# Narrow matmul rounds of a hybrid decoder step: prefix state, cache values, decay sums and GLA outputs regrouped

**Profile.** How to read it: one execution, slowest core, us unless ns; L and a number is a source line. 1 busy time by engine, 2 the same in 40 slices (tenths; PEclk the granted TensorE clock), 3 DMA queues, 4 the chain that set the end, 5 groups by cost and what they waited for, 6 DMA issues and landing times.

```text
span 805.2 us, 10257 instructions; the slowest of 8 cores (799.7 to 805.2 us)
## 1 busy us (share of the span) xinstructions
PE 784.8 (97%) x4403; PEld 558.9 (69%) x4403; DVE 486.4 (60%) x391; ACT 424.8 (53%) x378; POOL 31.2 (4%) x49
## 2 busy tenths in 40 slices
PE   6899999998999999999999999999999999999995
PEld 6899989886888878875425566666666666666663
DVE  4772434424423434411256888888888888888886
ACT  5822233413425316222228667777777777767765
POOL 0020000011000010100201000000000000000001
PEclk9999999999999999999999999999999999999998
DMA  8864456357342446989999999999999999999993
GB/s 261 299 196 161 156 171 186 128 185 217 104 178 82 165 153 217 324 314 339 304 325 322 345 346 344 340 331 348 348 339 330 346 344 341 334 343 346 340 339 101
DMA packets 35377, 215.19 MB, mean 267 GB/s; under 512 B 5043, under 2 KB 5622, under 8 KB 16244
## 3 DMA queue, kind: packets, MB, share of 16 engines
q1 hardware_dynamic: 32964, 204.56, 75.1%
q0 software_dynamic: 2224, 9.70, 4.0%
q10 hardware_dynamic: 144, 0.27, 0.1%
HBM read 212.75 MB, written 1.78 MB: 266 GB/s over the span
## 4 chain that ended last, share of the span: by engine, by line
PE 84%; DMA 8%; ACT 3%; DVE 2%; SPq 1%; issue 1%; POOL 0%; DVEq 0%; ACTq 0%
PE psum L625 22%; PE psum L627 21%; PE psum L626 21%; PE psum L691 6%; DMA w_raw_low_place<-in_w_down 4%; PE psum L633 4%; DMA general<-in_cache_kT 2%; DMA general<-in_xT 2%; PE psum L640 2%; PE psum L661 2%; PE psum L1193 1%; DVE w_split_places L598 1%; ACT w_split_places L593 1%; PE psum L900 1%; PE psum L970 1%; SPq L586 1%
## 5 line engine op out<-in xcount | busy, mean ns | idle before, releaser
L598 DVE TENSOR_TENSOR w_lo_in<-w_raw,w_hi_in 128x1536 fp32r<-128x1536 f32 (+4 forms) x59 | 93.8, 1597 | 152.9 <-ACT w_hi_in L593 152.4
L593 ACT ACTIVATE w_hi_in<-w_raw 128x1536 fp32r<-128x1536 f32 (+4 forms) x59 | 78.7, 1342 | 131.9 <-PE psum L627 58.9
L625 PE MATMUL psum<-w_hi_in,inputs_split 128*128 128x384 f32 (+4 forms) x432 | 148.1, 343 | 0.1
L626 PE MATMUL psum<-w_hi_in,inputs_split 128*128 128x384 f32 (+4 forms) x432 | 144.9, 335 | 0.0
L627 PE MATMUL psum<-w_lo_in,inputs_split 128*128 128x384 f32 (+4 forms) x432 | 144.8, 336 | 0.0
L625 PEld LDWEIGHTS psum<-w_hi_in,inputs_split 128*128 128x128 f32 (+2 forms) x432 | 76.6, 177 | 18.7 <-issue 15.6
L625 PE MATMUL psum<-w_split_places,h_high_part 128*72 128x512 f32 x220 | 86.7, 394 | 0.1
L627 PE MATMUL psum<-w_split_places,h_high_part 128*72 128x512 f32 x220 | 86.7, 394 | 0.0
L626 PE MATMUL psum<-w_split_places,h_low_part 128*72 128x512 f32 x220 | 86.4, 393 | 0.0
L626 PEld LDWEIGHTS psum<-w_hi_in,inputs_split 128*128 128x128 f32 (+2 forms) x432 | 76.7, 177 | 2.9
L627 PEld LDWEIGHTS psum<-w_lo_in,inputs_split 128*128 128x128 f32 (+2 forms) x432 | 76.5, 177 | 3.0
(11 more groups left out here) (309 smaller groups left out, 1192.7 us busy)
## 6 DMA issues: line engine op xcount, KB each, us to landing
w_raw<-in_w SPq DMA_DIRECT2D x45, 768.0 KB, 6.9
general<-in_w_gate SPq DMA_DIRECT2D x12, 1024.0 KB, 20.7
general<-in_w_up SPq DMA_DIRECT2D x12, 1024.0 KB, 23.4
general<-in_w_down SPq DMA_DIRECT2D x9, 1024.0 KB, 26.7
w_raw<-in_w_down SPq DMA_DIRECT2D x7, 1024.0 KB, 26.9
w_raw_high_place<-in_w_gate SPq DMA_DIRECT2D x6, 1024.0 KB, 19.9
w_raw_low_place<-in_w_gate SPq DMA_DIRECT2D x6, 1024.0 KB, 17.4
w_raw_high_place<-in_w_down SPq DMA_DIRECT2D x6, 1024.0 KB, 27.8
```

The costliest lines, as they stand in the source:

```text
L593: act.activation(w_hi[split_slot(i)][:, x], raw[raw_slot(i)][:, x], ACT.Copy).then_inc(whi_done, 1)
L598: dve.tensor_tensor(w_lo[split_slot(i)][:, x], raw[raw_slot(i)][:, x], w_hi[split_slot(i)][:, x].bitcast(F32), ALU.subtract).then_inc(wlo_ ...
L625: pe.matmul(out, a_hi_, b_hi_, start=first, stop=False, skip_group_check=True)
L626: pe.matmul(out, a_lo_, b_hi_, start=False, stop=False, skip_group_check=True)
```

**Starting point.**

| what | before |
|---|---|
| time, median of 3 | 808.74 us (808.66 to 810.2) |
| the profiled execution's own time | 807.23 us |
| its span, slowest core (all: 799.7 to 805.2) | 805.2 us |
| TensorE matmul busy | 784.8 us (97%) |
| VectorE, ScalarE busy | 486.4, 424.8 us |
| chain that ended last | PE 84%, DMA 8%, ACT 3%, DVE 2% |
| of it, the transfer `w_raw_low_place<-in_w_down` | 4% |
| output products (L633, L640) in the chain | 4%, 2% |
| DMA share, GB/s, 450 to 750 us | 0.99 to 1.01, 338 to 346 |

**Task.**

```python
# attention of new tokens over cached rows (6 heads x 128)
s = jnp.einsum('bthd,btjhd->bthj', q, kg) * (Dh ** -0.5)
p = jnp.exp(s - m); den = jnp.sum(p, -1, keepdims=True)
o = jnp.einsum('bthj,btjhd->bthd', p, vg) / den
...
# GLA, 4 heads, DK = 96, DV = 192, chunks of 32 tokens
def step(S, inp):
    qc, kc, vc, gc = inp
    b = jnp.cumsum(gc, axis=2)
    qe = qc * jnp.exp(b)
    ke = kc * jnp.exp(-b)
    A = jnp.where(tril, jnp.einsum('bhid,bhjd->bhij', qe, ke), 0.0)
    o = jnp.einsum('bhij,bhjv->bhiv', A, vc) + jnp.einsum('bhid,bhdv->bhiv', qe, S)
    bl = b[:, :, -1:, :]
    S = jnp.exp(bl)[:, :, 0, :, None] * S + jnp.einsum('bhjd,bhjv->bhdv', kc * jnp.exp(bl - b), vc)
    return S, o
...
x = x + jnp.einsum('btm,md->btd', mix, w_o)
f = jax.nn.silu(h2 @ w_ffn_gate) * (h2 @ w_ffn_up)
x = x + f @ w_ffn_down
```

**Change tried.** Two tiles of cache values are taken together: four heads of the first tile, four of the second, then the remaining two heads of both in the four row groups at once; the outputs of heads 4 and 5 are then the sum of two row groups. The prefix state computes heads 0 to 2 in 64 and 32 output rows, and head 3 in three pieces of 32 in the rows above them. The sums over the later tiles are now one row each, copied by ScalarE over row 0 of the decays, with a first row of ones in the triangular matrix. Chunk products 1 and 2 alternate by head, and the GLA output products run by head instead of by chunk.

```diff
--- before.py
+++ after.py
@@ -134,6 +134,7 @@
 
     col("ident")[:] = np.eye(P)
     col("after")[:] = np.tril(np.ones((P, P)), -1) / GATE_NORM
+    col("after")[0, :] = 1.0
     col("sixteenth")[:] = 1 / GATE_NORM
     for r in range(MINE):
         for c in range(MINE):
@@ -726,8 +727,7 @@
             return psum[0:MINE, 4 + h // 2, DV * (h % 2):DV * (h % 2) + DV]
 
 
-        dec_out = cring[0:DEC, 1, :]
-        QUAD_AT = [P * (j + min(j, HA - 4)) for j in range(4)]
+        dec_out = cring[0:DEC, 0:2, :].rearrange("p a b -> p (a b)")[:, 2 * DA - 8 * P:2 * DA]
         dec_turned = psum[:, 4, 2 * P:2 * P + HA * DEC].rearrange("p (h t) -> p h t", h=HA)
 
         OWN_T = [(PRE, MINE)]
@@ -806,7 +806,7 @@
                     pool.wait_ge(c_used, (c - 4) // NG * NG + NG)
                 pool.dma_start(key_pieces[c % 4], cache_kT[c % HA // NG + HG * (c % NG), c // HA]).then_inc(c_in[c % 4], 16)
             for t in range(RT):
-                pool.wait_ge(c_used, 2 * HA + t - 1 if t >= 2 else (2 * HA - 4 + t) // NG * NG + NG)
+                pool.wait_ge(c_used, 2 * HA + t // 2 * 2 if t >= 2 else (2 * HA - 4 + t) // NG * NG + NG)
                 pool.dma_start(cring[:, t % 2, :], cache_v[t]).then_inc(c_in[t % 2], 16)
 
             pool.wait_ge(do_t, 1)
@@ -957,32 +957,45 @@
                 pe.wait_ge(own_ev, 2)
                 pe.transpose(psum[0:DEC, 3, 0:DROWS], p_d[0:DROWS, PIECE:PIECE + DEC], ident[0:DROWS, 0:DROWS]).then_inc(d_t, 1)
 
+            def decode_value(t, h, quad):
+                v = cring[:, t % 2, :] if t < RT else vt[0:DEC, 4, :]
+                r0, b = 32 * quad, P * (h // 4)
+                return pe.matmul(psum[r0:r0 + DEC, 4, b:b + P], pTd[0:P if t < RT else DEC, t, DEC * h:DEC * h + DEC],
+                                 v[:, P * h:P * h + P], start=t == 0 and h < 4, stop=t == RT, skip_group_check=True)
+
             def decode_values(t):
 
                 if t == 0:
                     pe.wait_ge(d_c, 9)
                     pe.wait_ge(ga_T, 5)
-                if t < RT:
-                    pe.wait_ge(c_in[t % 2], 16 * (HA // 2 + t // 2) + 16)
-                v = cring[:, t % 2, :] if t < RT else vt[0:DEC, 4, :]
+                for u in (t, t + 1):
+                    pe.wait_ge(c_in[u % 2], 16 * (HA // 2 + u // 2) + 16)
+                    for h in range(4):
+                        decode_value(u, h, h)
+                for quad in range(4):
+                    mm = decode_value(t + quad // 2, 4 + quad % 2, quad)
+                mm.then_inc(c_used, 2)
+
+            def decode_values_new():
                 for h in range(HA):
-                    r0, b = 32 * (h % 4), P * (h // 4)
-                    mm = pe.matmul(psum[r0:r0 + DEC, 4, b:b + P], pTd[0:P if t < RT else DEC, t, DEC * h:DEC * h + DEC],
-                                   v[:, P * h:P * h + P], start=t == 0 and h < 4, stop=t == RT, skip_group_check=True)
-                mm.then_inc(c_used if t < RT else d_o, 1)
+                    mm = decode_value(RT, h, h % 4)
+                mm.then_inc(d_o, 1)
 
             def decode_out_turn():
 
                 pe.wait_ge(do_c, 4)
-                for h in range(HA):
-                    a = QUAD_AT[h % 4] + P * (h // 4)
-                    mm = pe.transpose(psum[:, 4, 2 * P + DEC * h:2 * P + DEC * h + DEC], dec_out[:, a:a + P], ident[0:DEC, 0:DEC])
+                for h in range(4):
+                    pe.transpose(psum[:, 4, 2 * P + DEC * h:2 * P + DEC * h + DEC], dec_out[:, 2 * P * h:2 * P * h + P], ident[0:DEC, 0:DEC])
+                for h in (4, 5):
+                    for quad in (h - 4, h - 2):
+                        a = 2 * P * quad + P
+                        mm = pe.matmul(psum[:, 4, 2 * P + DEC * h:2 * P + DEC * h + DEC], dec_out[:, a:a + P], ident[0:DEC, 0:DEC],
+                                       start=quad < 2, stop=quad >= 2, skip_group_check=True)
                 mm.then_inc(do_t, 1)
 
-            def values(*ts, more=None):
+            def values(t, more=None):
                 def run():
-                    for t in ts:
-                        decode_values(t)
+                    decode_values(t)
                     if more:
                         more()
                 return run
@@ -1081,34 +1094,35 @@
                           start=True, stop=True).then_inc(z_mm, 1)
 
             by_tokens(pe, "vc0", 0, TILES, ALL, GLA_FREE(kc_ev, 3), {2: decode_turn, 4: gate_turn})
-            by_tokens(pe, "vc0", 1, TILES, ALL, None, {1: values(0, 1, more=u_turn), 3: values(2, 3)})
+            by_tokens(pe, "vc0", 1, TILES, ALL, None, {1: values(0, more=u_turn), 3: values(2)})
             gates(0)
             gates(1)
-            by_tokens(pe, "vc0", 2, TILES, ALL, None, {1: values(4, 5, more=pool_maps), 3: values(6, 7)})
+            by_tokens(pe, "vc0", 2, TILES, ALL, None, {1: values(4, more=pool_maps), 3: values(6)})
             gates(2)
             gates(3)
-            by_tokens(pe, "vc0", 3, TILES, ALL, None, {1: values(8, 9), 2: values(RT), 3: lambda: gates(4)})
+            by_tokens(pe, "vc0", 3, TILES, ALL, None, {1: values(8), 2: decode_values_new, 3: lambda: gates(4)})
             decode_out_turn()
 
-            def suffix_sums(t, bank):
-
-                if t < 2:
-                    pe.wait_ge(ls_done, 3 - t)
-                n = PRE_ROWS[t]
-                mm = pe.matmul(psum[0:n, bank, 0:CK], C("after", n)[:, 0:n], gg[0:n, t, :], start=True, stop=t == 3)
-                if t < 3:
+            def later_sums():
+                pe.wait_ge(ls_done, 3)
+                for t in range(3):
                     rows = PRE_ROWS[3] if t == 2 else P
                     rest = (later[:, 1], later[:, 0], gg[:, 3])[t]
-                    mm = pe.matmul(psum[0:n, bank, 0:CK], C("sixteenth", rows)[:, 0:n], rest[0:rows], start=False, stop=True)
+                    mm = pe.matmul(psum[32 * t:32 * t + 1, 4, 0:CK], C("sixteenth", rows)[:, 0:1], rest[0:rows], start=True, stop=True)
                 mm.then_inc(e_mm, 1)
 
+            def suffix_sums(t, bank):
+
+                n = PRE_ROWS[t]
+                pe.matmul(psum[0:n, bank, 0:CK], C("after", n)[:, 0:n], gg[0:n, t, :], start=True, stop=True).then_inc(e_mm, 1)
+
             def next_sums(t, bank):
-                pe.wait_ge(e_ev, t - 1)
+                pe.wait_ge(e_ev, 4 + t - 1)
                 suffix_sums(t, bank)
 
             def own_sums():
 
-                pe.wait_ge(e_ev, 4)
+                pe.wait_ge(e_ev, 8)
                 pe.matmul(psum[0:MINE, 4, 0:CK], C("upto_own", MINE), gg[0:MINE, 4, :], start=True, stop=True)
                 pe.matmul(psum[0:MINE, 5, 0:CK], C("after_own", MINE), gg[0:MINE, 4, :], start=True, stop=True).then_inc(b_mm, 1)
 
@@ -1135,11 +1149,9 @@
             def head(bank, h):
                 return psum[:, bank + h // 2, DV * (h % 2):DV * (h % 2) + DV]
 
-            def chunk_products(c, bank):
+            def chunk_product(c, bank, h):
                 r = slice(CHUNK * c, min(CHUNK * c + CHUNK, MINE))
-                for h in range(HC):
-                    mm = pe.matmul(head(bank, h)[0:DK], kd[r, DK * h:DK * h + DK], vc[r, 4, DV * h:DV * h + DV], start=True, stop=True)
-                mm.then_inc(s_mm, 1)
+                return pe.matmul(head(bank, h)[0:DK], kd[r, DK * h:DK * h + DK], vc[r, 4, DV * h:DV * h + DV], start=True, stop=True)
 
             def o_chunks(*ks):
 
@@ -1189,18 +1201,22 @@
 
                 pe.wait_ge(kp_done, t + 1)
                 n = PRE_ROWS[t]
-                for h in range(HC):
-                    mm = pe.matmul(head(6, h)[0:DK], kc[0:n, t, DK * h:DK * h + DK], vc[0:n, t, DV * h:DV * h + DV],
-                                   start=t == 0 and h % 2 == 0, stop=t == 3, skip_group_check=True)
+                for h in range(HC - 1):
+                    for a, b, of in ((0, 64, h), (64, DK, h), (DK, P, HC - 1)):
+                        k0 = DK * h + a if of == h else DK * of + 32 * h
+                        mm = pe.matmul(head(6, h)[a:b], kc[0:n, t, k0:k0 + b - a], vc[0:n, t, DV * of:DV * of + DV],
+                                       start=t == 0 and h % 2 == 0, stop=t == 3, skip_group_check=True)
                 if t == 3:
                     mm.then_inc(s_mm, 1)
 
             pe.wait_ge(vc_ev, 8)
             o_chunks(0)
-            o_chunks(1)
             pe.wait_ge(g_done, 3)
             pe.wait_ge(a_done, 2)
             pe.wait_ge(z_ev, 5)
+            later_sums()
+            o_chunks(1)
+            pe.wait_ge(e_ev, 4)
             suffix_sums(0, 5)
             suffix_sums(1, 4)
             o_chunks(2)
@@ -1223,12 +1239,17 @@
             for h in range(HC):
                 mm = pe.matmul(psum[0:MINE, 3, MINE * h:MINE * h + MINE], qkT[0:DK, 1, h, :], qkT[0:DK, 0, h, :], start=True, stop=True)
             mm.then_inc(am_mm, 1)
-            chunk_products(0, 4)
+            for h in range(HC):
+                mm = chunk_product(0, 4, h)
```

(38 more changed lines are left out.)

**Predicted.** The prediction took the weight stream, not TensorE alone, to set the end: of about 6 us saved on TensorE it kept 1.2 (cache values), 1.8 (DMA gaps closed) and perhaps 0.4 behind, about 3.4, giving 805.4 us, range 802.8 to 808.3.

**Outcome.** Change in run time: +0.53%.

| what | before | after |
|---|---|---|
| time, median | 808.74 us | 813.87 us |
| ratio to the kernel before, 95% interval | | 1.0053 (1.0036 to 1.0071) |
| the profiled execution's own time | 807.23 us | 815.68 us |
| its span, slowest core | 805.2 us | 813.5 us |
| spans of all cores | 799.7 to 805.2 us | 805.6 to 813.5 us |

The change makes the kernel slower by 0.53%. The two profiled executions lie 8.4 us apart, more than the medians (5.1 us), because the profile before is on the short side of its kernel's runs and the one after is the longest of its five; what follows is therefore read from stretches, on all cores.

The account below looks back on a forecast made before the run.

Parts of the forecast that it names:

- Three rounds save 0.37 each, 1.5 in all: Prefix products on TensorE: a tile takes 1.47 us in four rounds; three rounds save 0.37 each, 1.5 us in all.
- strongest way to the other side: Column groups of unequal width do not run side by side: 3.3 us a tile, 7.3 us more on TensorE, 810.8 us.
- The sums of the later tiles: TensorE: three ones-products (2.1 us) go, against about 0.7 for three one-row sums side by side, saving 1.4 us.
- ScalarE's four copies: Four new small ScalarE copies were to lie under the output-projection chunk between them (2.8 us).
- Chunk products (0.7): TensorE: chunks 1 and 2 side by side in 1.47 us instead of 2.20, saving 0.7.
- GLA outputs by head (1.3): TensorE: GLA outputs by head take about 1.4 us instead of 2.76, saving 1.3.
- The cache values, forecast at 1.2 us: TensorE: two tiles in three rounds, about 0.74 us instead of 0.98; five pairs save 1.2, before the stream is dense.
- the end is set by when the weight stream is through: Kernel end: set by the weight stream, not TensorE alone; of the later 5 us, some 1.8 close DMA gaps around 390 to 405 us.
- the 3.4 us that the prediction gave: Whole kernel: what the end keeps of about 6 us saved on TensorE, about 3.4 us.

**Why the prediction was wrong.**

The main cause first. The changed kernel computes the prefix state in pieces of 64, 32 and 32 output rows, and TensorE does not run pieces of different width side by side: at each change between 64 and 32 wide it finishes what it has and starts again, at about 0.14 us, so a head takes two rounds and two changes where one round was meant. A tile takes 2.75 us instead of 1.47, the four tiles 10.99 instead of 5.88. With the old prefix state put back and all else changed, the kernel took 808.4 us against 809.9 (ratio 0.9973, against 1.0053 for the whole change); with the new prefix state alone it took 815.5 (1.0066). With pieces all 32 wide, a third more products, a tile took 1.11 us and the kernel 807.6 against 810.4 (0.9970).

The trace agrees with the Trainium skill, TensorEngine Tiling (Array Packing), section Key Properties: "Changing tiling mode (not just tile) drains the TensorE"; its section Available Configurations lists 128x64 and 128x32 as two such modes. The 0.14 us is measured here.

Point by point:

- "Three rounds save 0.37 each, 1.5 in all" for the prefix state was the step that failed. It counted column groups and not their widths. In place of 1.5 us saved it was 5.1 us lost (5.88 to 10.99). The prediction named unequal widths as its strongest way to the other side, with 7.3 us more and 810.8 us. The mechanism priced there was not quite the one at work: nine products one by one would be 3.3 us a tile, whereas the two 32 wide pieces of a head do run together. By the prediction's own terms that case makes 811.4 us, 7.3 us more and 4.6 less for the other parts, and not 810.8. What that sum lacked was the weight stream behind it, below.
- The sums of the later tiles were to save 1.4 us and saved 0.8: the products before added up to 5.26 us (0.84, 0.65, 0.65, 0.65, 0.84, 0.84, 0.79), after to 4.48 (1.36, 1.49, 0.84, 0.79). The three one-row sums took 1.36 us and not 0.7: the third runs over 64 input rows and the first two over 128, and its weights were loaded only 0.74 us after theirs. TensorE stops in the same way between a tile of 128 and one of 64 input rows in the kernel with one width, so this is the likely cause; the sums were not measured with equal rows. ScalarE's four copies were hidden, as said.

```profile
360.38 0.09 PEld L1111 LDWEIGHTS psum<-general,tab 128*1 128x1 f32 x2 [0.34 <-issue]
361.12 0.08 PEld L1111 LDWEIGHTS psum<-general,tab 64*1 64x1 f32 x2 [0.65 <-issue]
```

- The turning of the decode outputs has eight products in place of six and took 1.09 us (0.20 and 0.89) in place of 0.32. That was not in the sum. From the last cache product to the first prefix product TensorE needed 62.6 us before and 62.7 after: these 0.8 us and those of the sums cancel.
- Chunk products (0.7) and GLA outputs by head (1.3) came as forecast: 2.20 to 1.47 and 2.76 to 1.42 us.
- The cache values, forecast at 1.2 us, saved 1.1 on five cores (29.2 to 29.5 us from first to last in place of 30.3 to 30.6) and less or nothing on three (29.9, 30.3 and 31.1): the two ring buffers now come free together, and TensorE waited up to 1.4 us in all for cache tiles on one core.
- That the end is set by when the weight stream is through was right in kind, and its sign was lost with that of the prefix state. The prefix tiles stand ahead of output-projection chunks whose buffers the next weight loads need. Loads that were 9.6 us apart came 11.4 us apart, and the DMA engines stood idle for 4.5 to 9.0 us between 350 and 440 us in place of 1.8 to 2.7. So TensorE, 3.2 us late at the GLA outputs, then also waited up to 3.4 us in the FFN (323.1 against 319.7 us from the first to the last transpose of the gated FFN values) and up to 2.4 us behind it (27.3 us from there to the end of the span against 24.9), 1.5 to 5.3 us in all and 3.4 on the median core. From the first prefix product to the end the median core needs 443.3 us, against 435.0. With the old prefix state put back TensorE was 5.4 us sooner at the GLA outputs than in the changed kernel and then waited as long (about 3.2 us on the median core), and the median core needed 436.2 us: there the stream, without its gap, was through about 7 us earlier. With the new prefix state alone, where TensorE came 2.1 us later than in the changed kernel (34.2 us on a core at full clock) and the gap was as wide (7.2 to 9.9 us idle), it waited only 0 to 1.5 us. So the stream is delayed by its gap, and TensorE pays what of this delay it doesn't have itself. That the gap is the whole of the stream's delay is argued from these stretches and was not tested by itself.
- The kernel before was nearer to a tie than the prediction had it. There all eight cores pass the FFN in 319.6 to 319.7 us, so TensorE did not wait for weights in it. But each gain on it uncovers the stream: with pieces of one width TensorE is 3.5 us sooner through the GLA outputs and up to 1.1 us sooner through the cache values, the DMA engines have no gap left, and the kernel gains 0.3%, 2.4 us. That is below the 3.4 us that the prediction gave for the working form of the change.
- Not foreseen was the clock, worth up to 3.2 us on some cores, below.

The size of the loss is therefore: 3.2 us on TensorE net in this stretch, 0 to 3.2 us of clock, 3.4 us on the median core of waiting for the stream that was interrupted, less up to 1.1 us of cache values. These are of the profiled execution, which is longer than the median; the split of the difference between the medians, 4 to 5 us in all, was not measured. It also stays open why the kernels with an unbroken stream do not end sooner still. Between 450 and 750 us the cores moved 341 to 342 GB/s in the trace before and 339 to 341 in all the others, half a per cent or 1 to 2 us over the FFN, and no run tells whether that comes of the kernels or of the chip and the hour.

**What to carry to other kernels.**

Products meant to share the array should be of one width (output rows all up to 32, or all 64) and of one number of input rows; where shapes are mixed, cut the wide ones down, or put all of one width ahead of all of the other, since more products of one width were faster (1.11 us for twelve) than fewer of two (2.75 us for nine). Where a stream of weights runs at its full rate, ask of each delay which buffer is freed later by it: small work ahead of a chunk's last reader delays the stream and can be paid twice. And a gain on TensorE is worth only what the stream leaves: compare the length of the stretch that reads the weights (here the FFN) on all cores to see whether it waits.

**What the runs showed of the hardware.**

- A round of up to four fp32 products over 128 rows with 192 columns takes 0.323 us when they have one width; a change between 64 and 32 output rows costs 0.14 us. A change from 128 to 64 input rows at one width is such a stop as well: the weights of the second of two tiles were first loaded at 377.20 us, 0.30 us after the last load of the first, though all pieces were 32 wide. Products of 8 and then 32 output rows over 128 input rows followed each other without one.
- Between 350 and 440 us the granted clock fell only on some cores of kernels with prefix products at two widths, after the last of these products. Between 375 and 400 us it was 0.86 or 0.93 on four of the changed kernel's cores, on three of the four read with the new prefix state alone and on one with the 64 wide pieces first; it was 1.00 on all eight cores of the kernel before, with the old prefix state put back, and with pieces of one width. The four cores of the changed kernel needed 33.7 to 35.4 us from the first prefix product to the GLA outputs, the four others 32.1 or 32.2. This is the row of one of them, where a mean of 0.66 over 10 us is a mixture of the two levels of 2.4 and 1.2 GHz:

```profile
380.00:390.00 10.00, 10.00 (x52) 4.73 (x52) 0.79 (x2) 4.58 (x10) 2.77 (x5) 0.66 0.57 177
```

TensorE is busy for 10.00 of the 10.00 us in that row; what it had done just before the fall was 5.5 us of narrow products, one or two side by side, with a stop at each change. The same work packed into 2.08 us left the clock at 1.00. Why four cores fell and four did not, after the same products, stays open. The Trainium skill, TensorE: Matmul & The Clock Gate, Part 1: The HAM clock gate, describes a gate with two states, set by how busy TensorE has been recently. The rows agree with the two levels; an idle TensorE, which the page names for the lower one, they do not show.
- Both ends of a tie are seen in the FFN: the same 319.6 to 319.7 us on all eight cores before, and 320.2 to 323.1 us with the old prefix state put back, where TensorE came to it 2.1 us earlier.
